# Small fp32 products widened to the full array: a two-layer hybrid trunk with a mixture of experts

## The edit

Products that used only a part of the array's rows or columns get operands of 128 rows or columns. The added parts are zeros, columns of the identity or of neighbouring constants whose results are not read, or rows that meet zeros. The number of products and their order stay. The norm sums write 128 output rows instead of 8; the spreading reads 128 rows; the a/b and router products take 72 columns of a joined tile of weights (`wsm`) instead of 8; the 64-row products of the sample tile and of the half chunks in gc, R, NT, u, w, o and the state products s00 to s31 contract over 128 rows, as do the slot products of the experts (gates and place transposes). A memset of 56 columns is new. The levels t, x and y of the sample tile, its products p with 16 columns, and s0 and s1 are not touched.

```diff
-            ("wab", [128, KT, 8], f32), ("wrt", [128, KT, NE], f32), ("brt", [128, NE], f32),
+            ("wsm", [128, 8 * KT + NE * KT + 64], f32),
...
         def picked(i):
-            return con[:, o + 7 - i:o + 15 - i]
+            return con[:, o + 7 - i:o + 135 - i]
         def spread(i):
-            return C("ident", 8)[:, i:i + 1].broadcast_to([8, 128])
+            return C("ident")[:, i:i + 1].broadcast_to([128, 128])
...
-                act.activation(std[0:8, :], PS[4][0:8, 0:T], ACT.Sqrt, bias=4e-6).then_inc(nrm_root, 1)
+                act.activation(std[:, :], PS[4][:, 0:T], ACT.Sqrt, bias=4e-6).then_inc(nrm_root, 1)
...
-                pe.matmul(PS[4][0:8, 0:T], picked(i), sq[:, i % 2, :], ...)
+                pe.matmul(PS[4][:, 0:T], picked(i), sq[:, i % 2, :], ...)
...
-                    ins = pe.matmul(bank[0:8, 0:T], w[:, k, :], X[:, k, :], ...)
+                    ins = pe.matmul(bank[0:WIN, 0:T], wsm[:, at + 8 * k:at + 8 * k + WIN], X[:, k, :], ...)
...
-                    ins = pe.transpose(bank[0:rows(t), 8 * t:8 * t + 8], std[0:8, cols(t)], C("ident", 8)[:, 0:8])
+                    ins = pe.transpose(bank[0:rows(t), WIN * t:WIN * t + WIN], std[0:WIN, cols(t)], C("ident", WIN)[:, 0:WIN])
...
-                        ins = pe.matmul(b[0:8, 0:T], picked(h), sq[:, h % 2, :], ...)
+                        ins = pe.matmul(b[:, 0:T], picked(h), sq[:, h % 2, :], ...)
-                    ins = pe.matmul(b[:, 0:T], spread(int(name[1])), rstd[0:8, :], start=True, stop=True)
+                    ins = pe.matmul(b[:, 0:T], spread(int(name[1])), rstd[:, :], start=True, stop=True)
...
-                        ins = pe.matmul(out4(h, 128, r), gb[0:r, h, :], cum, start=True, stop=True)
+                        ins = pe.matmul(out4(h, 128, r), gb[:, h, :], cum, start=True, stop=True)
-                        ins = pe.transpose(out4(h, r, r), NN[0:r, h, 0:r], C("ident", r)[:, 0:r])
+                        ins = pe.transpose(b[0:r, 128 * h:128 * h + 128], NN[:, h, 0:r], C("ident"))
-                            ins = pe.matmul(out4(h, 128, r), vb[0:r, h, :], YY[0:r, h, 0:r], start=True, stop=True)
+                            ins = pe.matmul(out4(h, 128, r), vb[:, h, :], YY[:, h, 0:r], start=True, stop=True)
-                        ins = pe.matmul(out4(h, 128, r), kb[0:r, h, :], YY[0:r, h, 0:r], start=True, stop=True)
+                        ins = pe.matmul(out4(h, 128, r), kb[:, h, :], YY[:, h, 0:r], start=True, stop=True)
-                        ins = pe.matmul(out4(h, 128, 64), vn[q, h, :], aT[q, h, q], ...)
+                        ins = pe.matmul(out4(h, 128, 64), vn[:, h, :], aT[:, h, q], ...)
-                    ins = pe.matmul(b[:, :], kd[0:64, h, :], vblk[:, 4 * half:4 * half + 4, :], start=True, stop=True)
+                    ins = pe.matmul(b[:, :], kd[:, h, :], vblk[:, 4 * half:4 * half + 4, :], start=True, stop=True)
...
-                            ins = pe.matmul(PS[3][:, 2 * j:2 * j + 2], Pm[0:rows(t), p % 2, t, j, :].bitcast(f32),
-                                            gate[0:rows(t), t, i:NE + 1:NE - i], ...)
+                            ins = pe.matmul(PS[3][:, 2 * j:2 * j + 2], Pm[:, p % 2, t, j, :].bitcast(f32),
+                                            gate[:, t, i:NE + 1:NE - i], ...)
-                            ins = pe.transpose(PS[3 + j][:, cols(t)], Pm[0:rows(t), e // 2 % 2, t, j, :].bitcast(f32),
-                                               C("ident", rows(t))[:, 0:rows(t)])
+                            ins = pe.transpose(PS[3 + j][:, 128 * t:128 * t + 128], Pm[:, e // 2 % 2, t, j, :].bitcast(f32),
+                                               C("ident"))
...
-                dve.reciprocal(rstd[0:8, :], std[0:8, :]).then_inc(nrm_inv, 1)
+                dve.reciprocal(rstd[:, :], std[:, :]).then_inc(nrm_inv, 1)
...
-                dve.tensor_copy(gb[0:r, :, :], along(sc[0:r, 0, t, :], 128)).then_inc(gb_made, 1)
+                dve.tensor_copy(gb[:, :, :], along(sc[:, 0, t, :], 128)).then_inc(gb_made, 1)
...
+            dve.memset(wsm[:, BRT + NE:BRT + 64], 0.0)
```

More of the change, by code:

```diff
@@ L52 @@
 MRAW, MS = 7, 4
+WIN = 72
 SCAT = 3
@@ L97, in lay @@
             return out + [at]
-        (con, par, X, Xh, Xl, raw, Wh, Wl, wab, wrt, brt, sq, std, rstd, ab, sc, gs, tmp3, gate, posm,
+        (con, par, X, Xh, Xl, raw, Wh, Wl, wsm, sq, std, rstd, ab, sc, gs, tmp3, gate, posm,
          gslot, flag, warm, row, TOP) = lay(
@@ L118, in build @@
                                      [1, 3, UNIT], [1, 3, UNIT], [1, KT, 8]))
+        WAB, WRT, BRT = 0, 8 * KT, 8 * KT + NE * KT
+        wab = wsm[:, WAB:WRT].rearrange("p (k n) -> p k n", n=8)
+        wrt = wsm[:, WRT:BRT].rearrange("p (k n) -> p k n", n=NE)
+        brt = wsm[:, BRT:BRT + NE]
+        assert WRT + NE * (KT - 1) + WIN <= 8 * KT + NE * KT + 64
         (G, EXT) = lay(TOP, ("G", [128, 24, T], f32))
@@ L136, in build @@
         gb, dec, uu, wT, vn, tt = XX, YY, XX, T1, NN, yb
-        (vblk, _) = lay(E3 - size([1, 2, T]) - 4 * size([1, H, 128]), ("vblk", [64, NSEQ, 128], f32))
+        (vblk, _) = lay(E3 - size([1, 2, T]) - 4 * size([1, H, 128]), ("vblk", [128, NSEQ, 128], f32))
         (pw, _) = lay(max(E1, E2), ("pw", [128, 2, PB + SEQ], f32))
@@ L156, in build @@
         (yl1, _) = lay(SQAT, ("yl1", [128, D], f32r))
-        assert size([1, D]) <= size([1, KT, NE]) + size([1, NE]) + size([1, 2, T]) + size([1, T])
+        assert size([1, D]) <= size([1, NE * KT + 64]) + size([1, 2, T]) + size([1, T])
         yh, yl = (yh0, yh1), (yl0, yl1)
@@ L752, in ab_part @@
                     act.wait_ge(ab_made, l + 1)
-                    act.activation(std[0:8, :], PS[6][0:8, 0:T], ACT.Copy).then_inc(ab_moved, 1)
+                    act.activation(std[0:WIN, :], PS[6][0:WIN, 0:T], ACT.Copy).then_inc(ab_moved, 1)
                     return
@@ L756, in ab_part @@
                 for t in range(3):
-                    ins = act.activation(ab[0:rows(t), t, :], PS[7][0:rows(t), 8 * t:8 * t + 8], ACT.Copy)
+                    ins = act.activation(ab[0:rows(t), t, :], PS[7][0:rows(t), WIN * t:WIN * t + 8], ACT.Copy)
                 ins.then_inc(ab_copied, 1)
@@ L839, in delta @@
                 elif name == "rs":
-                    act.activation(std[0:8, :], b[0:8, 0:T], ACT.Sqrt, scale=1.0 / 128, bias=1e-6).then_inc(inc, 1)
+                    act.activation(std[:, :], b[:, 0:T], ACT.Sqrt, scale=1.0 / 128, bias=1e-6).then_inc(inc, 1)
                 elif name == "gc":
@@ L854, in delta @@
                 elif name == "NT":
-                    act.activation(NT[0:r, :, 0:r], b4[0:r], ACT.Copy).then_inc(inc, 1)
+                    act.activation(NT[0:r, :, 0:r], b[0:r, :].rearrange("p (h n) -> p h n", h=H)[:, :, 0:r], ACT.Copy)\
+                        .then_inc(inc, 1)
                     for m in (2, 3) if t == 2 else ():
@@ L931, in router @@
                 act.wait_ge(rt_made, 1)
-                act.activation(std[0:8, :], PS[6][0:8, 0:T], ACT.Copy).then_inc(rt_moved, 1)
+                act.activation(std[0:WIN, :], PS[6][0:WIN, 0:T], ACT.Copy).then_inc(rt_moved, 1)
             def gates_everywhere():
@@ L1117, in ssq, with eight @@
                 pe.wait_ge(sqr_done, l * 8 + i + 1)
-                pe.matmul(PS[4][0:8, 0:T], picked(i), sq[:, i % 2, :], start=(i == 0), stop=(i == 7)).then_inc(ssq_done, 1)
-            def eight(w, bank, x_ready, made):
+                pe.matmul(PS[4][:, 0:T], picked(i), sq[:, i % 2, :], start=(i == 0), stop=(i == 7)).then_inc(ssq_done, 1)
+            def eight(at, bank, x_ready, made):
                 for k in range(KT):
@@ L1124, in eight @@
                         pe.wait_ge(aff_done, x_ready + k + 1)
-                    ins = pe.matmul(bank[0:8, 0:T], w[:, k, :], X[:, k, :], start=(k == 0), stop=(k == KT - 1))
+                    ins = pe.matmul(bank[0:WIN, 0:T], wsm[:, at + 8 * k:at + 8 * k + WIN], X[:, k, :], start=(k == 0),
+                                    stop=(k == KT - 1))
                 ins.then_inc(made, 1)
@@ L1137, in ab_part @@
                     pe.wait_ge(state_in, 48 * (l + 1))
-                    eight(wab, PS[6], shifts(l, 1) - KT if l else 0, ab_made)
+                    eight(WAB, PS[6], shifts(l, 1) - KT if l else 0, ab_made)
                 else:
@@ L1163, in delta @@
                 p = "s" if t == 2 else "p"
-                cum = C("cum_" + p, r)
+                cum = C("cum_" + p)
                 heads = range(H)
@@ L1183, in delta @@
                         pe.wait_ge(rms_sq, l * 4 + h + 1)
-                        ins = pe.matmul(b[0:8, 0:T], picked(h), sq[:, h % 2, :], start=(h == 0), stop=(h == H - 1))
+                        ins = pe.matmul(b[:, 0:T], picked(h), sq[:, h % 2, :], start=(h == 0), stop=(h == H - 1))
                         if h < 2:
@@ L1188, in delta @@
                     pe.wait_ge(nrm_inv, l + 1)
```

(33 more changed lines are left out.)

## The program it belongs to

```python
g = -jnp.exp(a_log) * jax.nn.softplus(a_raw + dt_bias)
q = l2norm(q) * DN_DK ** -0.5;  k = l2norm(k)
gc = jnp.cumsum(g, axis=-1)                       # in chunks of 64 (prompt) or 8 tokens
decay = jnp.exp(jnp.where(causal, gc[..., :, None] - gc[..., None, :], -jnp.inf))
N = jnp.einsum('...id,...jd->...ij', kb, kf) * decay * strict
Tm = triangular_solve(eye + N, eye)               # in the kernel by doubling, levels t, x, y
u = Tm @ (vf * beta);  w = Tm @ (kb * eg)
vnew = u_c - w_c @ S
o = qg_c @ S + a_c @ vnew
S = S * gl_c + kd_c.T @ vnew
...
logits = xt @ w_router + b_router
vals, idx = lax.top_k(logits, TOP_K)
```

## The kernel as it stood

| what | value |
|---|---|
| median of 3 runs (lowest, highest) | 1558.15 us (1555.36, 1558.52) |
| the profiled execution: its span | 1559.4 us |
| PE busy | 1464.3 us (94%) |
| PE weight loads busy (beside the matmuls) | 1303.3 us (84%) |
| DVE, ACT, POOL busy | 1104.3 (71%), 890.3 (57%), 297.8 us (19%) |
| chain that ended last | PE 32%, DVE 7%, ACT 2% of the span |

### Profiler output for the unedited kernel

How to read it: one execution, slowest core, us unless ns; L and a number is a source line. 1 busy time by engine, 2 the same in 40 slices (tenths; PEclk the granted TensorE clock), 3 DMA queues, 4 the chain that set the end, 5 groups by cost and what they waited for, 6 DMA issues and landing times. The chain is left out here.

```text
span 1559.4 us, 22820 instructions
## 1 busy us (share of the span) xinstructions
PE 1464.3 (94%) x8591; PEld 1303.3 (84%) x8591; DVE 1104.3 (71%) x1541; ACT 890.3 (57%) x1597; POOL 297.8 (19%) x295
## 2 busy tenths in 40 slices
PE   8999899999899999989998989998999999999995
PEld 6889898888699999968898988885788888888883
DVE  6867766649654444388776666596888888889884
ACT  5667586623344233356676766332587677677773
POOL 0057585000000000100375760001300000000001
PEclk9999999979899999989999999899799999999998
DMA  6322223413355445333232244134588998898880
GB/s 260 123 94 82 82 85 110 163 55 102 122 151 164 137 144 167 119 112 105 87 108 67 96 114 145 48 112 171 221 328 327 351 354 331 303 387 346 293 318 36
DMA packets 59077, 269.65 MB, mean 173 GB/s; under 512 B 9232, under 2 KB 9872, under 8 KB 50128
## 3 DMA queue, kind: packets, MB, share of 16 engines
q1 hardware_dynamic: 57552, 263.11, 47.8%
q0 software_dynamic: 1408, 4.99, 0.8%
HBM read 258.21 MB, written 9.86 MB: 172 GB/s over the span
## 5 line engine op out<-in xcount | busy, mean ns | idle before, releaser
L1064 PE MATMUL ps<-Xh,Wl 128*128 128x320 f32 x964 | 324.8, 337 | 17.2 <-DVE Wl L1919 7.8
L2063 DVE TENSOR_TENSOR ml<-mraw,mh 128x1408 fp32r<-128x1408 f32 (+1 forms) x216 | 307.1, 1456 | 37.7 <-ACT mh L947 37.3
L947 ACT ACTIVATE mh<-mraw 128x1408 fp32r<-128x1408 f32 (+1 forms) x216 | 267.4, 1253 | 108.3 <-PE ps L1402 79.6
L1065 PE MATMUL ps<-Xl,Wh 128*128 128x320 f32 x964 | 305.8, 317 | 0.0
L1066 PE MATMUL ps<-Xh,Wh 128*128 128x320 f32 x964 | 305.7, 317 | 0.0
L575 POOL TENSOR_TENSOR cacc<-cacc,G 128x320 f32<-128x320 f32 x240 | 249.8, 1041 | 287.5 <-ACT G L723 258.4
L1924 DVE TENSOR_TENSOR Wl<-raw,Wh 128x1024 fp32r<-128x1024 f32 x137 | 180.1, 1315 | 90.9 <-ACT Wh L652 90.2
L1064 PEld LDWEIGHTS ps<-Xh,Wl 128*128 128x128 f32 x964 | 189.3, 196 | 41.2 <-issue 26.1
L1065 PEld LDWEIGHTS ps<-Xl,Wh 128*128 128x128 f32 x964 | 189.5, 197 | 0.3
L1066 PEld LDWEIGHTS ps<-Xh,Wh 128*128 128x128 f32 x964 | 188.4, 195 | 0.0
L652 ACT ACTIVATE Wh<-raw 128x1024 fp32r<-128x1024 f32 x137 | 143.5, 1050 | 39.7 <-PE ps L1066 31.9
(11 more groups left out here) (354 smaller groups left out, 2844.5 us busy)
## 6 DMA issues: line engine op xcount, KB each, us to landing
mraw<-w_moe SPq DMA_DIRECT2D x128, 704.0 KB, 8.4
raw<-w_mix SPq DMA_DIRECT2D x67, 1024.0 KB, 4.9
mraw<-w_moe SPq DMA_DIRECT2D x88, 512.0 KB, 4.7
fraw<-w_ffn SPq DMA_DIRECT2D x44, 512.0 KB, 3.6
fraw<-w_ffn SPq DMA_DIRECT2D x16, 704.0 KB, 4.1
Ss<-st_delta SPq DMA_DIRECT2D x2, 2048.0 KB, 9.2
o_delta_s<-Ss SPq DMA_DIRECT2D x8, 512.0 KB, 2.6
raw<-w_mix SPq DMA_DIRECT2D x4, 512.0 KB, 4.6
```

The costliest lines, as they stand in the source:

```text
L947: act.activation(mh[:, n % MS, 0:w], mraw[:, n % MRAW, 0:w], ACT.Copy).then_inc(m_hi, 1)
L1064: pe.matmul(out, wl, xh, start=start, stop=False)
L1065: pe.matmul(out, wh, xl, start=False, stop=False)
L2063: dve.tensor_tensor(ml[:, n % MS, 0:w], mraw[:, n % MRAW, 0:w], mh[:, n % MS, 0:w].bitcast(f32), ALU.subtract).then_inc(m_lo, 1)
```

## A guess before measuring

TensorE, busy 94% of the span, was taken to bound the kernel. 6.5 us of clock regained, less 1 us for transposes and half a microsecond for waits, gave -5 us: 1558 to 1553 us, range 1543 to 1560 us.

## On the chip

New time over old: 0.985, so faster.

The kernel with the change took 1534.45 us (median of 4 executions, 1529.51 to 1537.14), the kernel before 1558.34 us beside it (4 executions, 1555.36 to 1559.31). The ratio is 0.985 with a 95% interval of 0.9829 to 0.9871: 24 us faster, where 5 us were predicted.

The account below looks back on a forecast made before the run.

Parts of the forecast that it names:

- The widening shortens none by itself and costs next to nothing.: On TensorE: no instruction removed or shortened; norm sum 432 ns into 8 output rows, 445 ns into 128.
- half a microsecond for such waits: Of the clock time taken back, half a microsecond is lost to waits for other engines.
- A third of the 20 us of lacking clock comes back, 6.5 us.: In four stretches with small products, lacking 20.0 us, wide products hold the clock up; 6.5 us comes back.
- a loss that stays: Sample tile's products with 16 columns take 22.1 us and stay as they are, untouched by the change.
- 1 us for longer transposes.: Some 25 transposes get more moving columns, costing an estimated 1 us in all.
- The way to 1562 us: Drops come from idle time and short products alone; longer transposes and a drop elsewhere cost; slower by over 0.2%: 0.14.

Follow-up runs that it names:

- the first steps of the sample tile: Kernel before with only gc, R, NT and the copies that feed them widened from 64 to 128 rows in the sample tile: 1556.79 us, ratio 0.9997.

## Afterwards

### Why the prediction was wrong

The direction was right and the size was not: 5 us faster were predicted, in a range of 1543 to 1560 us, and it was 24 us, 1534.45 us.

**"The widening shortens none by itself and costs next to nothing."** This step, that wider operands shorten nothing on TensorE, failed, and it holds the main cause: the span weighted with the mean granted clock fell from 1500.4 to 1487.1 us, 13 of the 24 us. The prediction compared a norm sum into 8 output rows with one into 128 (432 and 445 ns) and concluded that width is free. The duration of a product doesn't hold the price: it stands in the starts of the products around it. A narrow product among products of the full array starts later (0.24 us in place of 0.15 us behind the one before), and the full product behind it starts when it is nearly through (0.63 us behind its start, in place of 0.30 us). Products added between large ones at full clock showed it by themselves: the same product cost 0.40 us more with 64 rows and 0.29 us more with 8 columns than with the full array, and no more with 72 columns. The Trainium skill has the rule, in TensorEngine Tiling (Array Packing), Key Properties: "Changing tiling mode (not just tile) drains the TensorE". The traces agree in that the pauses stand at the changes of shape, and give them a price: 0.3 to 0.4 us for a narrow fp32 product between full ones. The same page of the Trainium skill, in Available Configurations, lists modes of 128, 64 and 32 columns, which fits that 72 columns cost as much as 128.

**Its size, and the waits.** Over the stretches at full clock in both traces the change took 19.6 us from the groups of small products. In the time 13 us of it arrived; PE's waits grew by 6.4 us, from 84.9 to 91.3 us. With the 16 state products alone widened, where PE sets the pace, the span weighted with the clock fell by 6.9 us and the kernel took 1553.34 us beside 1558.29 us. With the norm products alone widened that weighted span didn't fall (1500.3 us beside 1500.4 us), though their groups were 7.9 us shorter: PE waited 6.5 us longer, 4.8 us of that for VectorE's k tiles and low parts of weights, and the kernel took 1555.82 us. The prediction took half a microsecond for such waits; that term was too small by a factor of over ten.

**"A third of the 20 us of lacking clock comes back, 6.5 us."** Lacking clock is the span times one less the mean granted clock. It did come back, and more of it: from 56.0 to 45.2 us, 10.8 us (known to some 3 us). The prediction's reason, that wide products hold the clock up because they keep more of the array busy, is not shown. It came with the delta rule's short products; with these alone widened (cumulated decays, decay rows, turned N, u, w and outputs) it was 45.5 us, and the kernel took 1544.40 us. With the norm products (54.1 us) or the state products (58.4 us) alone it didn't come back. No smaller part explains it: u, w and output alone left it at 55.1 us, the first steps of the sample tile alone at 56.0 us, both together made it 50.3 us, and the half chunks of the prompt tiles alone raised it to 62.5 us (beside 56.5, 55.4, 55.4 and 56.5 us of the kernel before, in this order). The untouched products with 16 columns, which the prediction put down as a loss that stays, took part: 22.1 us of busy time before, 17.6 us after, as fewer of them ran at the lower level.

**"1 us for longer transposes."** No run took it alone. The transposes that place tokens in the experts' slots, 8 of some 25, stand in four groups at full clock, and these got 0.53 us shorter each, so there it was no loss.

**The other side.** The way to 1562 us, that the drops come from idle time and short products alone and nothing is given back, did not happen for the whole. But with the norm products, the first steps, or u, w and output widened alone no clock came back beyond the scatter, and with the half chunks alone the kernel was slower, 1563.59 us beside 1558.44 us.

The main cause in one sentence: about 13 of the 24 us are pauses at changes of the array's shape, which TensorE no longer makes between small and large products, and about 11 us are granted clock, which came back when the short delta products were wide together. Why the clock holds with some sets and not with others is open. The runs changed both width and the pauses at a change of shape at once, so they can't tell which of the two the clock follows; the same pauses without the narrow width were not tried. That the router's, the a/b and the slot products carry the last 3.5 us is only inferred, by difference and from their groups, which got 4.2 us shorter in the trace.

### What to carry to other kernels

Look at the distance between starts around a small product and not at its duration: where a product with fewer than 128 rows, or with few columns, stands among full ones, count 0.3 to 0.4 us, once for a group of narrow products in a row (the groups here gained 0.1 to 0.5 us), and fill it up with zeros if its moving columns stay the same. Then ask whether PE sets the pace there, since 8 us won ahead of a VectorE wait came to nothing. Split every time into weighted time and lacking clock, over several executions, before crediting a part; parts that change the clock don't add.

### What the runs showed of the hardware

- The price of a change of shape hardly depends on the narrow product's length: +0.40 us with 320 moving columns, +0.33 us with 64.
- 72 of 128 columns behave as the full array: 1.126 us against 1.125 us.
- The durations of a PE that is busy nearly all the time hide this. The durations of the 8591 matmuls add up (overlaps counted twice) to 2840 us before and 2831 us after, while PE's busy time fell by 35 us (1464.3 to 1429.7 us).
- With 64 rows the two records of one fp32 product start 0.10 us further apart than with 128 rows, 0.37 against 0.27 us with 320 moving columns; with 8 columns they don't.
- A wider product can cost clock elsewhere: with the half chunks alone widened weighted time fell by 1.3 us and lacking clock rose by 6.0 us, and the kernel took 1563.59 us beside 1558.44 us.
- The lacking clock varies between executions of one kernel: in the 19 beside the first runs its standard deviation was 3.4 us, that of the weighted time 1.8 us, and the times went from 1550.43 to 1561.27 us. A kernel that differs from the one before only behind 434 us had its windows from 300 to 340 us at 0.96 and 0.70, where the one before had 0.83 and 0.74.
